# Identity products into an unread PSUM bank, issued by TensorE ahead of some of its waits, in a two-layer fp32 transformer step

## The edit

A helper issues n products of the 128x128 identity with itself, fp32, into the first 128 columns of a bank that nobody reads at that time. It is called after each of the first six modulation chunks (5 products), in the norms other than the first before the tiles 0 and 2 (13 and 6), after the second norm of each layer (8), and in the expert part between the logits and the rank products (9), between the rank products and the barrier (11), and between the first expert's transposes and its products (5). Nothing else is changed, and what is computed stays the same.

```diff
+                def idle_work(n, bank):
+                    for _ in range(n):
+                        mm(psum[bank][:, 0:P], ident, ident, start=True, stop=True)
...
                 def norm(n, m, tiles=range(NT)):
                     for t in tiles:
+                        if n:
+                            idle_work((13, 0, 6)[t], 6)
                         pe.wait_ge(htok_made, NT * n + t + 1)
...
                 for k in range(DK):
                     ada_chunk()
+                    if k < DK - 2:
+                        idle_work(5, 5)
...
                     norm(2 * l + 1, (ffn, moe)[l])
+                    idle_work(8, 6)
...
                 last.then_inc(lg_psum, 1)
+                idle_work(9, 6)
                 pe.wait_ge(route_made, 2)
...
                 last.then_inc(rank_psum, 1)
+                idle_work(11, 6)
                 barrier(pool_too=True)
...
                 turn(0)
+                idle_work(5, 5)
                 with pe.Fori(0, EXPERTS - 2) as e:
```

More of the change, by code:

```diff
@@ L717, in pe_dense, with pe_moe @@
                 down_block(5, DENSE - 2, DENSE - 1, 0, False, True)
-            def pe_moe(pe, mm, mm3, barrier):
+            def pe_moe(pe, mm, mm3, barrier, idle_work):
                 tr = nc.tensor.transpose
@@ L1924, in _ @@
                     else:
-                        pe_moe(pe, mm, mm3, barrier)
+                        pe_moe(pe, mm, mm3, barrier, idle_work)
 _INS = ["x_prompt", "x_sample", "cache_ckv", "cache_krope", "state_ret", "c", "c_ctx", "attn_norm", "ffn_norm", "w_ada",
```

## The computation

```python
for l in range(2):
    sh1, sc1, g1, sh2, sc2, g2 = silu(c) @ w_ada[l] + b_ada[l]       # one row for context, one for latent
    h = modulate(rmsnorm(x, attn_norm[l]), sh1, sc1)
    x = x + g1 * mix(h)            # h @ w_in, latent attention and retention, then @ w_out
    h = modulate(rmsnorm(x, ffn_norm[l]), sh2, sc2)
    x = x + g2 * (swiglu(h) if l == 0 else moe(h))

def moe_ffn(h, w_router, wg, wu, wd):
    vals, idx = lax.top_k(h @ w_router, 2)
    combine = sum(one_hot(idx, 8) * softmax(vals)[..., None])
    return sum(combine[:, e:e+1] * swiglu(h, wg[e], wu[e], wd[e]) for e in range(8))
```

## Baseline

| | |
|---|---|
| median of 3 runs | 1385.85 us (1384.45 to 1390.74) |
| profiled execution: its own time | 1389.81 us |
| profiled execution: span of the trace | 1388.2 us |
| TensorE busy | 1266.3 us, 91% of the span |
| VectorE busy | 844.8 us, 61% |
| ScalarE busy | 649.5 us, 47% |
| mean granted TensorE clock | 0.968 of full |
| chain that ended last | PE 78%, DVE 11%, DMA 4%, issue 3%, ACT 3% |

### One profiled run, no edit

One profiled execution on the slowest core, in us unless ns is written; L12 is line 12 of the kernel. 1 busy time (PEld: TensorE's weight loads), 2 busy tenths in 40 slices (PEclk: granted clock), 3 DMA queues, 4 the chain that ended last, 5 costly groups with the idle time before them and its releaser, 6 DMA issues.

```text
span 1388.2 us, 17898 instructions
## 1 busy us (share of the span) xinstructions
PE 1266.3 (91%) x6450; PEld 1042.9 (75%) x6451; DVE 844.8 (61%) x934; ACT 649.5 (47%) x818; POOL 210.6 (15%) x288
## 2 busy tenths in 40 slices
PE   4899988988999999979998997799999999999994
PEld 0676665768999999967776775588888888888872
DVE  0533465673343333463356676588888888987988
ACT  1342334432232322324233543377877877776771
POOL 1211932121000000021093212000000000000044
PEclk9899999988999999989999998799999999999998
DMA  9665654659444253236565033489889989889991
GB/s 339 201 235 199 239 195 171 208 167 364 170 138 134 91 172 100 99 116 245 182 233 205 25 112 109 188 288 370 328 330 366 333 329 372 326 333 348 333 376 46
DMA packets 99945, 316.41 MB, mean 228 GB/s; under 512 B 7552, under 2 KB 36448, under 8 KB 93744
## 3 DMA queue, kind: packets, MB, share of 16 engines
q1 hardware_dynamic: 89808, 280.73, 55.5%
q0 software_dynamic: 10080, 34.92, 7.8%
HBM read 298.28 MB, written 17.34 MB: 227 GB/s over the span
## 4 chain that ended last, share of the span: by engine, by line
PE 78%; DVE 11%; DMA 4%; issue 3%; ACT 3%; POOL 0%; SPq 0%; ACTq 0%; DVEq 0%
PE bank L1702 16%; PE bank L1704 15%; PE bank L1703 15%; PE bank L698 6%; PE bank L681 4%; PE bank L683 4%; PE bank L682 4%; PE bank L1715 3%; DMA raw<-in_w_in 3%; PE bank L750 2%; DVE wlo L1368 2%; PE bank L1867 2%; DMA raw<-in_w_ada 2%; PE bank L1878 1%; DVE wlo L402 1%
## 5 line engine op out<-in xcount | busy, mean ns | idle before, releaser
L402 DVE TENSOR_TENSOR wlo<-raw,whi 128x1408 fp32r<-128x1408 f32 (+1 forms) x126 | 176.9, 1431 | 43.2 <-ACT whi L397 42.9
L402 DVE TENSOR_TENSOR wlo<-rawx,whi 128x1408 fp32r<-128x1408 f32 (+2 forms) x126 | 181.7, 1481 | 19.6 <-ACT whi L397 19.4
L397 ACT ACTIVATE whi<-raw 128x1408 fp32r<-128x1408 f32 (+1 forms) x126 | 150.7, 1215 | 70.2 <-PE bank L1704 69.9
L1368 DVE TENSOR_TENSOR wlo<-raw,whi 128x2048 fp32r<-128x2048 f32 (+3 forms) x42 | 89.1, 2126 | 144.5 <-ACT whi L1148 144.4
L1702 PE MATMUL bank<-whi,xeh 128*128 128x512 f32 (+1 forms) x432 | 164.1, 380 | 2.9 <-DVE xel L560 1.5
L397 ACT ACTIVATE whi<-rawx 128x1408 fp32r<-128x1408 f32 (+2 forms) x126 | 150.8, 1214 | 31.4 <-PE bank L1704 30.7
L1704 PE MATMUL bank<-whi,xel 128*128 128x512 f32 (+1 forms) x432 | 162.7, 377 | 0.0
L1703 PE MATMUL bank<-wlo,xeh 128*128 128x512 f32 (+1 forms) x432 | 161.1, 373 | 0.0
L1148 ACT ACTIVATE whi<-raw 128x2048 fp32r<-128x2048 f32 (+3 forms) x42 | 72.3, 1722 | 175.8 <-DMA raw<-in_w_in 138.8
L1702 PE MATMUL bank<-whi,hTh 128*128 128x512 f32 (+2 forms) x336 | 127.4, 379 | 11.5 <-DVE wlo L1368 9.0
L1703 PE MATMUL bank<-wlo,hTh 128*128 128x512 f32 (+2 forms) x336 | 124.2, 370 | 0.0
(11 more groups left out here) (314 smaller groups left out, 2394.2 us busy)
## 6 DMA issues: line engine op xcount, KB each, us to landing
raw<-in_w_ada SPq DMA_DIRECT2D x48, 1024.0 KB, 6.6
raw<-in_w_exp_gate SPq DMA_DIRECT2D x36, 704.0 KB, 6.1
raw<-in_w_exp_up SPq DMA_DIRECT2D x36, 704.0 KB, 6.2
rawx<-in_w_exp_gate SPq DMA_DIRECT2D x36, 704.0 KB, 6.7
rawx<-in_w_exp_up SPq DMA_DIRECT2D x36, 704.0 KB, 7.0
raw<-in_w_exp_down SPq DMA_DIRECT2D x45, 512.0 KB, 5.6
rawx<-in_w_exp_down SPq DMA_DIRECT2D x45, 512.0 KB, 5.7
raw<-in_w_in SPq DMA_DIRECT2D x16, 1024.0 KB, 5.1
```

Of the source, the lines that this page charges most:

```text
L397: s.activation(expert_split(wflat[0], n), expert_raw(n), ACT.Copy).then_inc(unit_hi, 1)
L402: v.tensor_tensor(expert_split(wflat[1], n), expert_raw(n), expert_split(wflat[0], n).bitcast(f32), ALU.subtract).then_inc(unit_lo, 1)
L1368: v.tensor_tensor(wlo[:, q["m"] % RING, 0:z], raw[:, q["n"] % RING, 0:z], whi[:, q["m"] % RING, 0:z].bitcast(f32), ALU.subtract).then_inc( ...
```

## A guess before measuring

TensorE was taken to bound most of the kernel, but to wait for VectorE where the change acts, then run at the lower clock. Terms of 12 us, discounted to about 7.5 us, gave 1378.5 us, range 1372 to 1387.

## On the chip

The edit saved 0.6% of the run time.

| | before | after |
|---|---|---|
| median | 1385.98 us (7 runs, 1384.16 to 1393.58) | 1379.47 us (7 runs, 1376.64 to 1382.20) |
| ratio of times, 95% interval | | 0.994 (0.9918 to 0.9961) |
| profiled execution: its own time / span | 1389.81 / 1388.2 us | 1378.40 / 1376.8 us |
| mean granted TensorE clock | 0.968 | 0.986 |
| TensorE instructions / busy | 6450 / 1266.3 us | 6706 / 1278.1 us |

A forecast was written before the change was run, and what follows sets the result against it.

The forecast's parts named there:

- 3.4 us of faster products that spread the modulation row: Modulation: the first four spread products, 6.78 us in 8 instructions, would take half the time, 3.4 us less.
- 1.8 us at the router: Router: the first 12 or so products, at 0.32 us each before, would run faster, 1.8 us in sum.
- 1.0 us of the second norm's transposes: Second norm: one tile of transposes on its path would take half the time, 1.0 us less.
- half of the dense part's 1.8 us lost to full DMA engines: Dense part's start: 13 products gain 0.14 us each, 1.8 us, counted half lost because DMA share is 1.01.
- 2.4 us of the gather: Gather after the routing: 12 matmuls taking 5.18 us, against 2.76 us twenty microseconds later, would gain 2.4 us.
- 1.5 us of the first expert products: Expert part: the first expert products would gain about 1.5 us, an estimate by the same halving.
- The risk that was named: Blocks before barrier, rank products and inside layer-1 input projection outlast waits by 1 to 2.5 us each: 1391 us; slower, 0.07.
- counting each as won with two chances in three: Discount on every place but the dense part, whose 1.8 us was counted half lost; 12 us became about 7.5 us.

The follow-up runs named there:

- the second profile: The changed kernel profiled again with no further edit; measured again at 1382.06 us beside 1387.7 us of the kernel before, ratio 0.995.

## Afterwards

### Why the prediction was right in its mechanism and sum, and wrong in several terms

The change lets TensorE multiply the identity with itself while it waits. The prediction was 1378.5 us (1372 to 1387); the kernel takes 1379.47 us instead of 1385.98, a ratio of 0.994 (0.9918 to 0.9961), and 0.995 (0.9923 to 0.9977) when measured again.

**The main cause is the granted clock behind the waits.** In the kernel before, TensorE waited 3.96 us for the first tile of the second norm and 3.21 us for the gather behind the barrier, and its products there ran at the 1.2 GHz level; with the identity products in the waits they run at 2.4 GHz. Two gains are tied to their blocks by every profile, 4.1 us in sum. At the start of the dense part the matmuls follow each other 0.17 instead of 0.32 us apart, 1.9 us; the four kernels with the norms' blocks of 128 columns have it and none of the others. Behind the barrier the gather takes 3.02 instead of 5.18 us, and from the picks to the first expert product it is 6.7 instead of 8.8 us, 2.2 us; the routing's blocks alone give the same, and without the block of 11 products before the barrier it is 9.12 us. Another 1.55 us came in the first expert's products, with a looser tie that is told below. That makes 5.6 us, against 6.5 us between the medians and 5.6 us between those of the second measurement. The modulation row came 0.85 us earlier in the mean, with ranges that overlap, and the first dense product 0.3 us, which a kernel without the norms' blocks shows too. Against the gains stand up to 1.9 us that a block of 6 lost in the layer-1 input projection, told below; so the match of 5.6 us is no proof that these terms are all.

**It is the clock and not the timing.** With the same number of products, but 8 columns moved in each instead of 128, the clock stayed low through 20 us of modulation work without a gap, and the kernel was slower than before, ratio 1.0035 (1.0008 to 1.0062). At the second norm of layer 0, where the block took 2.96 us with 8 columns and 3.06 us with 128 and the waits were equal to 0.1 us, the second tile's transposes ran in 1.97 against 1.09 us. The Trainium skill, page "TensorE: Matmul & The Clock Gate", section "What's actually happening", says that the throttled state is the default and activity of TensorE releases it. The traces agree, with the limit just told: the six blocks of 8-column products did not release it.

**Predicted 3.4 us of faster products that spread the modulation row: mis-sized and not attributable.** The four spread products on the path took 5.23 us instead of 6.78, a gain of 1.55 us and not 3.4. Worse, the same stretch, from the modulation row to the first projection, took 13.5 to 14.8 us in four profiles with the blocks and 13.0 to 15.9 us in three without, so that even this difference may be chance. The step that failed took one execution's clock in this stretch for a fixed cost. The last block stands before the seventh of the eight chunks, and in the changed kernel TensorE still waits 1.25 us before the seventh, 1.44 us before the eighth and 0.87 us for the modulation row.

**Predicted 1.8 us at the router: got in one profile of four.** The profiles with the norms' blocks of 128 columns took 5.27, 6.83, 6.83 and 6.83 us from the first router product to the logits, those without 6.86 us and more. In the one that gained, the lower level fell on the added block just ahead of the router (8 products in 3.33 us instead of 1.95, granted clock 0.51); in the others it fell on the router's own products (granted clock 0.50 over 3.3 us of them in the second profile). That the blocks leave waits of 1.07, 1.36, 2.35 and 0.63 us even in the good case may be why the clock still falls there, which no run tested. The Trainium skill, page "TensorE: Matmul & The Clock Gate", section "What's actually happening", says that the number of slow matmuls at a kernel's start differs from run to run. The 5.27 and 6.83 us show such a difference in the middle of one, from the same code.

**Predicted 1.0 us of the second norm's transposes: 0.3 us at most.** They do fall from 1.97 to 1.10 us, but VectorE makes the tiles one after the other and bounds that stretch, 13.6 us before and 13.3 after. The kernel with the modulation's blocks alone took 13.3 us too.

**Predicted half of the dense part's 1.8 us lost to full DMA engines: nothing was lost.** All 1.9 us arrive at the second activation and stay; from there to layer 1 both kernels take 258.3 us. The DMA engines are as full as before (share 1.03 against 1.01), but the chain there goes from TensorE's bank to VectorE's product, ScalarE's split, VectorE's split and back to TensorE, and starts when TensorE is done; it moved as a whole. A full queue was read as a bound though no DMA ended a wait on the chain there.

**Predicted 2.4 us of the gather and 1.5 us of the first expert products: met in size,** with 2.2 us from the picks to the first expert product and 1.55 us behind it. The rest of the expert part, 485 us, carried the lead to the end unchanged. The second of the two is not owed to one block: it appeared (8.99 to 9.01 us instead of 10.56) in each kernel that had the norms' or the routing's blocks, even where the gather was slow, where the routing had no block at all, and with 8 columns. In the kernel before, the clock fell once more as these products began; in the kernel with the norms' blocks alone it did not, after the same wait of 1.49 us. What decides that was not found.

**The risk that was named, blocks that outlast their waits, was real.** One added product had been put at 0.21 us at the full level and 0.42 us at the lower one; a block of 13 took 3.06 us at the full level, 0.24 us each, and one of 6 took 2.76 us at the lower one, 0.46 us each. In one profile the block of 11 ran partly at the lower clock, 4.33 us instead of 2.70, and the picks came 0.8 us late; in two others with the block nothing was lost. Without it the stretch with the gather is 2.45 us slower. The block of 6 inside the layer-1 input projection, which the prediction had named at 1 to 2.5 us, ran at the lower clock in three of its four profiles, 2.76 instead of 1.50 us, and the next modulation chunk began 1.9 us late; nothing that this norm's blocks gained was found, as its first projection came 9.70 us after its first token tile with and without them. The kernel with all blocks at 8 columns, where most of them ran at the lower clock, lost 5.5 us at the modulation and 2.1 us at the barrier.

**Part of the good sum is luck.** The places taken together were put at 12 us and then cut to 7.5, by counting each as won with two chances in three. That the spread products, the router and the transposes would be the ones to miss, and the dense part and the expert products the ones to give their full amount, was not foreseen.

**What is open.** The difference of the two first profiles is 11.4 us; 2.4 us of it lie in the two mixing stretches. Together these stretches took between 500.4 and 508.5 us in seven profiles and show short dips of the clock at places that differ from run to run. In the second, with the block of 6 at its start, the three kernels without that block took 244.8, 245.3 and 248.6 us and the four with it 246.7, 247.0, 249.4 and 249.4. How much of the 1.9 us lost at its start lasts to its end, and whether the added products shift those dips, was not settled. The scatter of whole times goes with the clock: of 30 executions of the kernel before, the three with a mean granted clock of 0.959 span 1393.2 to 1393.9 us, the six with 0.970 or more 1382.1 to 1387.2 us. Nor was the sum of the parts settled: alone they gave ratios of 0.9963, 0.9963 and 0.9972, whose product is 0.990, while the whole gave 0.994 and 0.995; the intervals are wide enough for both.

### What to carry to other kernels

In this kernel, filling a wait with products paid where three things met: the clock fell in or behind the wait, real work of TensorE bounded the next microseconds, and the filler fitted into the wait. Put the filler where the products behind it are on the path and not where VectorE or a DMA bounds them (here the second norm's transposes and the modulation chunks), and size it so that what remains of the wait is short and the filler still ends in time at the lower level (here the block inside the layer-1 input projection did not, three times in four). One profile is one sample of the clock: profile the same kernel twice before a gain in a clock-sensitive stretch is put down to an edit.

### What the runs showed of the hardware

- Products that keep TensorE occupied don't always lift its clock. Chunks with blocks of 128x8 products between them took 1.94 us each, TensorE busy from 13 us on without a gap; with blocks of 128x128 products they took 1.06 us from the third on.
- In the fp32 product of a 128x128 identity the number of moved columns hardly sets the time at the lower clock: ten instructions took 2.30 us with 8 columns and 2.50 us with 128.
- The granted clock of the profile's rows read 1.00 from 10 to 30 us in the kernel before, while its chunks took 1.94 us, the time of the lower level. At the very start the durations, not the clock column, tell the level. The rows of that kernel:

```profile
10.00:20.00 10.00, 5.12 (x24) 0.61 (x24) 0.00 (x0) 0.00 (x0) 0.00 (x0) 1.00 1.01 388
20.00:30.00 10.00, 6.96 (x32) 0.61 (x24) 0.00 (x0) 0.00 (x0) 0.00 (x0) 1.00 1.00 402
```
